# A two-model block on one core: attention drains and score bias rearranged, beginning rebuilt

### What is the reference?

```python
def first_block(x, ...):
    for l in range(2):
        x = hybrid_layer(x, norm_w[l], w_in[l], ...)   # rmsnorm, h @ w_in, four mixers, x + mixed @ w_out
    return rmsnorm(x, final_norm_w)

def rmsnorm(x, g):
    return x * rsqrt(mean(x * x, axis=-1) + 1e-6) * g

def second_block(x, ctx, ...):                         # 256 latent and 256 context tokens
    for l in range(2):
        x, ctx = ffn1(x), ffn1(ctx)                    # modulate, swiglu, residual, layer_norm
        if l == 0: y = even_mixer(...)                 # gated linear attention and MLA, 4 heads each
        else:      y = odd_mixer(...)                  # neighbourhood attention, 16 heads of 64
        x = ffn2(layer_norm(ALPHA * x + g * y))

def neighbourhood_attention(q, k, v, k_ctx, v_ctx, rpb):
    s_nb = q @ k_window * 64**-0.5 + bias(rpb)         # masked 256 x 256 here
    s_cx = q @ k_ctx * 64**-0.5
    p = softmax(concat(s_nb, s_cx))
    return p_nb @ v_window + p_cx @ v_ctx
```

### What was edited?

- X is loaded in two halves on two queues; const follows the first slab. The squares of the second half are made on DVE, and the eight K tiles of squares are added to two before TensorE sums them.
- The three norms of the first model sum the squares with squares as weights and a column of ones as the moving operand, so that variance, root and reciprocal are 128 x 2; two matmuls then copy the result to rows in PSUM, which the scaling reads there.
- Slab 0 is split by halves of its K tiles (one remainder on GpSimd), slab 1 by halves of its columns. The first slab of each layer is taken K tile by K tile for both column halves.
- Even mixer: ScalarE drains the four ukv slabs; the last sum and its squares go by two heads at a time; the last long split moves into the attention. Odd mixer: ScalarE drains the last two slabs. In both, each of the first two scores waits for its own half of PSUM.
- Neighbourhood scores are computed negated. Instead of adding the bias and then taking the maximum over 512, DVE takes the minimum of the context half and then one fused add and minimum over the other half.

```diff
-            ch.after(dve.reciprocal(out, out))
+            dve.reciprocal(out, out).then_inc(ready, 1)
...
-            sp.wait_ge(acts_in, 16)
+            sp.dma_start(X[:, KT // 2:, 0:T], a["x"][:, KT // 2:, :]).then_inc(acts2_in, 16)
...
+                        if START[name] + k == 0:
+                            sp.dma_start(const[:, :], a["const"]).then_inc(const_in, 16)
...
+            pe.wait_ge(drained[1 - last.par], (last.d - 1) // 2 + 1)
             scores(0)
+            pe.wait_ge(drained[last.par], last.d // 2 + 1)
             scores(1)
...
-            act.wait_ge(on["oa_done"], 2)
-            act.activation(W[:, 0:4, :], ev["OA"][:, :, :], ACT.Square).then_inc(on["gq_sq"], 1)
+            for n, h in enumerate((2, 0)):
+                act.wait_ge(on["oa_done"], 2 + n)
+                act.activation(W[:, h:h + 2, :], ev["OA"][:, h:h + 2, :], ACT.Square).then_inc(on["gq_sq"], 1)
             for k in range(7):
-                act_ahead(act, Idx(START["uq"] + k))
+                i = Idx(START["uq"] + k)
+                if k < 6:
+                    act_ahead(act, i)
                 if k == 1:
                     act_root(act, tiny[:, 104:120])
+                if k >= 3:
+                    act.wait_ge(slab_used, i.base + 1)
+                    if k < 5:
+                        mm = act.activation(ml["KN"][:, 2 * (k - 3):2 * (k - 3) + 2, :], banks(i, 2 * T), ACT.Copy)
+                    else:
+                        mm = act.activation(ml["VM"][:, :, 256 * (k - 5):256 * (k - 4)],
+                                            banks(i, 512).rearrange("p a (b n) -> p (a b) n", b=2), ACT.Copy)
+                    mm.then_inc(drained[i.par], 1)
+            act_ahead(act, Idx(START["uq"] + 6))
...
-            dve.tensor_tensor(OA[:, :, :], OA[:, :, :], PS[:, 0:4, :], ALU.add).then_inc(on["oa_done"], 1)
-            dve.wait_ge(on["oa_done"], 2)
-            QN, VM = ml["QN"], ml["VM"]
+            for h in (2, 0):
+                dve.tensor_tensor(OA[:, h:h + 2, :], OA[:, h:h + 2, :], PS[:, h:h + 2, :], ALU.add).then_inc(on["oa_done"], 1)
+            dve.wait_ge(on["oa_done"], 3)
+            QN = ml["QN"]
             for k in range(7):
                 i = Idx(START["uq"] + k)
-                dve_ahead(dve, i)
-                dve.wait_ge(slab_used, i.base + 1)
-                if k < 2:
-                    mm = dve.tensor_copy(QN[:, 2 * k:2 * k + 2, :], banks(i, 2 * T))
-                elif k == 2:
-                    mm = dve.tensor_copy(ml["QR"][:, :, :], banks(i, 2 * T))
-                elif k < 5:
-                    mm = dve.tensor_copy(ml["KN"][:, 2 * (k - 3):2 * (k - 3) + 2, :], banks(i, 2 * T))
-                else:
-                    mm = dve.tensor_copy(VM[:, :, 256 * (k - 5):256 * (k - 4)],
-                                         banks(i, 512).rearrange("p a (b n) -> p (a b) n", b=2))
-                mm.then_inc(drained[i.par], 1)
-
+                if k < 6:
+                    dve_ahead(dve, i)
+                if k < 3:
+                    dve.wait_ge(slab_used, i.base + 1)
+                    dve.tensor_copy(QN[:, 2 * k:2 * k + 2, :] if k < 2 else ml["QR"][:, :, :], banks(i, 2 * T)).then_inc(drained[i.par], 1)
...
+                least, nm = tiny[:, 12 + v % 4:13 + v % 4], tiny[:, v % 4:v % 4 + 1]
+                ch.after(dve.tensor_reduce(least, PS[:, v % 4, T:2 * T], AX, ALU.min))
+                o = PS[:, v % 4, 0:T]
+                dve.tensor_tensor_reduce(out=o, in0=o, in1=od["RPB"][:, h, 3 - 2 * blk:7 - 2 * blk, :].rearrange("p r c -> p (r c)"),
+                                         scale=1.0, scalar=least, op0=ALU.add, op1=ALU.min, accum_out=nm).then_inc(on["n_soft"], 1)
...
+                if k >= 10:
+                    act.wait_ge(slab_used, i.base + 1)
+                    act.activation(od["NV"][:, :, 256 * (k - 8):256 * (k - 7)], banks(i, 512).rearrange("p a (b n) -> p (a b) n", b=2),
+                                   ACT.Copy).then_inc(drained[i.par], 1)
...
-                    mm = dve.tensor_scalar(od["NQ"][:, 2 * (k - 4):2 * (k - 4) + 2, :], banks(i, T), HD ** -0.5, None, ALU.mult)
+                    mm = dve.tensor_scalar(od["NQ"][:, 2 * (k - 4):2 * (k - 4) + 2, :], banks(i, T), -(HD ** -0.5), None, ALU.mult)
...
+                    pool.wait_ge(hi_done, 1)
+                    pool.tensor_tensor(k_half(low(Idx(0)), 1), k_half(raw[:, 0, :], 1), k_half(high(Idx(0)), 1).bitcast(F32), ALU.subtract)\
+                        .then_inc(on["first_lo"], 1)
...
-            act.dma_start(X[:, :, 0:T], a["x"]).then_inc(acts_in, 16)
-            for dst, src in ((const, "const"), (vec, "vec")):
-                act.dma_start(dst[:, :], a[src]).then_inc(consts_in, 16)
+            act.dma_start(X[:, 0:KT // 2, 0:T], a["x"][:, 0:KT // 2, :]).then_inc(acts_in, 16)
+            act.dma_start(vec[:, :], a["vec"]).then_inc(vec_in, 16)
+            act.wait_ge(on["one_set"], 1)
+            act.activation(tiny[:, 122:123], one[:, :], ACT.Sqrt)
...
-                    for n in range(4):
+                    for n in range(2):
                         squares(n)
-                act_root(act, tiny3[:, :])
+                    act.wait_ge(slab_full[0], 16)
+                    act.activation(k_half(high(Idx(0)), 0), k_half(raw[:, 0, :], 0), ACT.Copy).then_inc(on["first_hi"], 1)
+                act_root(act, tiny[:, 120:122])
                 if l == 0:
-                    split_hi(act, Idx(0), SIZE[0])
+                    act.activation(k_half(high(Idx(0)), 1), k_half(raw[:, 0, :], 1), ACT.Copy).then_inc(hi_done, 1)
...
-                if n:
-                    pe.wait_ge(on["rms_in"], n)
-                    pe.matmul(PS[:, 4, 0:T], ones, tiny2[:, :], start=True, stop=False)
-                for k in range(6 if n else 0, KT):
-                    pe.wait_ge(on["sq_ready"], 4 * n + k // 2 + 1)
-                    m = pe.matmul(PS[:, 4, 0:T], ones, b1["MIX"][:, k, :], start=k == 0, stop=k == KT - 1)
+                parts = (b1["MIX"][:, 0, :], b1["MIX"][:, 1, :]) if n == 0 else (tiny2[:, :], b1["MIX"][:, 6, :], b1["MIX"][:, 7, :])
+                for j, part in enumerate(parts):
+                    if n == 0:
+                        pe.wait_ge(on["sq_folded"], 1)
+                    elif j == 0:
+                        pe.wait_ge(on["rms_in"], n)
+                    else:
+                        pe.wait_ge(on["sq_ready"], 4 * n + 4)
+                    for t in range(2):
+                        m = pe.matmul(PS[:, 4 + t, 0:1], part[:, t * P:(t + 1) * P], one[:, :], start=j == 0, stop=j == len(parts) - 1)
                 m.then_inc(on["rms_sum"], 1)
+                if n == 0:
+                    pe.wait_ge(const_in, 16)
+                pe.wait_ge(on["rstd_ready"], n + 1)
+                for t in range(2):
+                    m = pe.matmul(PS[:, 6, t * P:(t + 1) * P], tiny[:, 120 + t:121 + t].broadcast_to([P, P]), ident, start=True, stop=True)
+                m.then_inc(on["rms_rows"], 1)
+
+            def first_slab(i, l):
+
+                slab_begin(pe, i)
+                for k in range(KT):
+                    pe.wait_ge(on["xl_written"], KT * l + k + 1)
+                    if l == 0 and k == KT // 2:
+                        pe.wait_ge(on["first_lo"], 1)
+                    for c in range(2):
+                        o = (c * KT + k) * P
+                        for j, (w, x) in enumerate(((high(i), xh), (high(i), xl), (low(i), xh))):
+                            m = pe.matmul(PS[:, i.par, c * T:(c + 1) * T], w[:, o:o + P], x[:, k, 0:T],
+                                          start=k == 0 and c == 0 and j == 0, stop=k == KT - 1 and j == 2, skip_group_check=True)
+                m.then_inc(slab_used, 1)
...
-                rstd(ch, dve, tiny3[:, :], PS[:, 4, 0:T], D)
+                st = tiny[:, 120:122]
+                inverse_root(ch, dve, st, dve.tensor_scalar(st, PS[:, 4:6, 0], 1.0 / D, EPS, ALU.mult, ALU.add), on["rstd_ready"])
...
+                    dve.tensor_tensor(M[:, 4:8, :], X[:, 4:8, 0:T], X[:, 4:8, 0:T], ALU.mult).then_inc(on["sq_ready"], 2)
+                    dve.wait_ge(on["sq_ready"], 4)
+                    ch.after(dve.tensor_tensor(M[:, 0:4, :], M[:, 0:4, :], M[:, 4:8, :], ALU.add))
+                    dve.tensor_tensor(M[:, 0:2, :], M[:, 0:2, :], M[:, 2:4, :], ALU.add).then_inc(on["sq_folded"], 1)
                 rms(l)
+                if l == 0:
+                    dve.wait_ge(on["first_hi"], 1)
+                    dve.tensor_tensor(k_half(low(Idx(0)), 0), k_half(raw[:, 0, :], 0), k_half(high(Idx(0)), 0).bitcast(F32), ALU.subtract)\
+                        .then_inc(lo_done["dve"], 1)
+                    dve.wait_ge(vec_in, 16)
+                dve.wait_ge(on["rms_rows"], l + 1)
                 def scaled(k):
                     dve.scalar_tensor_tensor(out=M[:, k, :], in0=X[:, k, 0:T], scalar=vcol("norm", l * KT + k),
```

(103 more changed lines are left out.)

7 lines of the change are left out of this document (3 added, 4 removed).

### What did one profiled run look like?

How to read it: one execution, slowest core, us unless ns; L and a number is a source line. 1 busy time by engine, 2 the same in 40 slices (tenths; PEclk the granted TensorE clock), 3 DMA queues, 4 the chain that set the end, 5 groups by cost and what they waited for, 6 DMA issues and landing times. The chain is left out here.

```text
span 2192.4 us, 28716 instructions
## 1 busy us (share of the span) xinstructions
PE 2076.3 (95%) x11984; PEld 1765.8 (81%) x11984; DVE 1375.4 (63%) x2055; ACT 750.4 (34%) x934; POOL 145.0 (7%) x127
## 2 busy tenths in 40 slices
PE   6999998999999898898999999899999989898997
PEld 6978977878887787577878887788888879678997
DVE  5866865776774557546775774555555355676554
ACT  4463464212212434234322212421221242455332
POOL 0410400000002000011000002000000200010001
PEclk9999999999999999999999999999999989999998
DMA  5643644554543210222544543332432333113542
GB/s 207 233 152 121 240 161 154 186 174 169 192 162 117 89 41 6 101 77 96 175 177 176 192 162 116 116 132 100 172 144 85 119 149 128 39 61 139 176 174 86
DMA packets 69210, 301.30 MB, mean 137 GB/s; under 512 B 6112, under 2 KB 24160, under 8 KB 49120
## 3 DMA queue, kind: packets, MB, share of 16 engines
q1 hardware_dynamic: 65712, 289.20, 37.7%
q10 hardware_dynamic: 3376, 10.37, 1.3%
HBM read 298.50 MB, written 1.05 MB: 137 GB/s over the span
## 5 line engine op out<-in xcount | busy, mean ns | idle before, releaser
L379 PE MATMUL PS<-xh,wh 128*128 128x512 f32 (+1 forms) x3740 | 1035.4, 351 | 21.2 <-DVE xl L2102 13.2
L379 PEld LDWEIGHTS PS<-xh,wh 128*128 128x128 f32 x3740 | 680.3, 190 | 115.1 <-DVE rest L344 9.2
L379 PE MATMUL PS<-xl,wh 128*128 128x512 f32 (+1 forms) x2134 | 730.2, 342 | 0.0
L340 ACT ACTIVATE wh<-raw 128x2048 fp32r<-128x2048 f32 (+3 forms) x228 | 390.3, 1713 | 341.9 <-PE PS L379 238.8
L344 DVE TENSOR_TENSOR wh<-raw,wh 128x2048 fp32r<-128x2048 f32 (+3 forms) x188 | 388.4, 2066 | 128.8 <-ACT wh L340 128.4
L379 PEld LDWEIGHTS PS<-xl,wh 128*128 128x128 f32 x2134 | 408.0, 191 | 45.4
L379 PE MATMUL PS<-HH,wh 128*128 128x512 f32 (+1 forms) x1408 | 399.0, 368 | 6.7 <-DVE wh L344 6.6
L379 PEld LDWEIGHTS PS<-HH,wh 128*128 128x128 f32 x1408 | 253.0, 188 | 55.9 <-DVE wh L344 9.0
L838 DVE CUSTOM_DVE_ANT_0 NRM<-SQ,CBR 128x1024 f32<-128x1024 f32 x240 | 283.8, 1219 | 6.1 <-DVE mod L838 0.5
L379 PE MATMUL PS<-HL,wh 128*128 128x512 f32 (+1 forms) x704 | 257.5, 366 | 0.0
L780 ACT ACTIVATE SI<-PS 128x512 f32<-128x512 f32 (+1 forms) x88 | 48.1, 546 | 605.0 <-PE PS L379 576.9
(11 more groups left out here) (336 smaller groups left out, 1885.2 us busy)
## 6 DMA issues: line engine op xcount, KB each, us to landing
raw<-ffi_dram SPq DMA_DIRECT2D x88, 1024.0 KB, 5.0
SQ<-adat_dram SPq DMA_DIRECT2D x120, 512.0 KB, 3.7
raw<-ffo_dram SPq DMA_DIRECT2D x64, 704.0 KB, 4.2
raw<-layer_dram SPq DMA_DIRECT2D x36, 1024.0 KB, 5.0
lent<-layer_dram SPq DMA_DIRECT2D x14, 1024.0 KB, 7.4
raw<-odd_dram SPq DMA_DIRECT2D x12, 1024.0 KB, 4.8
raw<-even_dram SPq DMA_DIRECT2D x9, 1024.0 KB, 4.9
raw<-eout_dram SPq DMA_DIRECT2D x4, 1024.0 KB, 4.9
```

Of the source, the lines that this page charges most:

```text
L340: act.activation(high(i)[:, 0:n], raw[:, i.slot, 0:n], ACT.Copy).then_inc(hi_done, 1)
L379: m = pe.matmul(out, w[rows, o:o + P], x, start=n == 0 and j == 0, stop=n == len(tiles) - 1 and j == 2)
```

### How long did it take before?

| what | value |
|---|---|
| time, median of 3 runs | 2193.74 us (2192.31 to 2195.79) |
| profiled execution, own time | 2194.16 us |
| its span in the trace | 2192.4 us |
| mean granted clock of TensorE | 0.974 |
| TensorE matmul (PE) busy | 2076.3 us, 95% |
| VectorE (DVE) busy | 1375.4 us, 63% |
| ScalarE (ACT) busy | 750.4 us, 34% |
| GpSimd (POOL) busy | 145.0 us, 7% |
| DMA, mean over the span | 137 GB/s |

### What was predicted before the run?

TensorE, 95% busy, was taken to set the pace, with gains only where it waits. Terms of 8 + 5 + 4.5 + 1 + 3 = 21.5 us gave 2172 us; a little left for losses made it 2173 us, range 2165 to 2184.

### What happened to the run time?

Change in run time: -1.1%.

| what | before | after |
|---|---|---|
| time, median | 2194.76 us (2192.31 to 2198.89, 4 runs) | 2171.53 us (2168.49 to 2174.85, 4 runs) |
| ratio to before, 95% interval | | 0.9893 (0.9871 to 0.9914) |
| profiled execution, own time | 2194.16 us | 2174.85 us |
| its span | 2192.4 us | 2173.0 us |
| mean granted clock | 0.974 | 0.972 |

The account below looks back on a forecast made before the run.

Parts of the forecast that it names:

- the K-tile order of layer 1's first slab: Layer 1's first slab, taken K tile by K tile, stops adding its second half behind the paced first: 2 us.
- The sum of 21.5 us: Whole kernel: gains of 8 + 5 + 4.5 + 1 + 3 us, giving 2172 us.
- the term of the beginning: 8 us at the start, plus 5 us together from the two later norms and layer 1's first slab.
- that of the even mixer: Even mixer: ScalarE takes over slab drains, scores start after the even banks, OA sum is halved; 4.5 us.
- I put the first slab matmul near 14 us: Start: first slab then paced by DVE at about 0.85 us per K tile, ending near 21.5; gain 8 us.
- under 1 us: First norm at the start: the copy of rows after the two-column root costs under 1 us.
- The compact root: Root on two columns saves about 1.5 us at each of the two later norms.
- ScalarE takes that over: Even mixer: ScalarE instead of DVE drains slabs, where TensorE waits 5.2 us for the last VM copy; within 4.5 us.
- The odd mixer: Odd entry gives 1 us; neighbourhood pairs save 8 us of DVE, counted as 3 us.
- That TensorE would be the bound: Neighbourhood pairs: TensorE is nearly as busy as DVE, waiting only 7.4 us for NP, so 3 us counted.
- a fused add and minimum at the reciprocal's rate: Neighbourhood pairs: 32 times about 1.05 us more on DVE, 34 us, ending near 2208 us; slower given 0.03.

### Why was the prediction right, and where its terms were not?

The forecast was 2173 us (2165 to 2184) and the time is 2171.5 us. The direction was right, and so were the three places of gain; one smaller item, the K-tile order of layer 1's first slab, gave nothing that the two traces show. The sum of 21.5 us met the measured 23.2 us partly by luck: the term of the beginning was too large and that of the even mixer too small.

**The main cause is TensorE's waits in three places, by the times the most at the start.** With the beginning and the three norms of the first model put back the kernel took 2182.87 us, 11.3 us more; with the even mixer put back 2179.70 us, 8.2 more; with the odd mixer put back 2174.48 us, 3.0 more. Together 22.5 us of the 23.2. (The kernel before took 2194.76 us beside the changed kernel and 2195.52 us beside these three; set against it, they are 10.6, 7.4 and 2.2 us, together 20.2.) Each of these differences carries the spread of a kernel's runs, some 2 to 3 us either way; that the first two are above zero is clear of it, the third is not quite. TensorE's idle, the span less its busy time, does not count matmuls that a low clock makes longer, and says the same more sharply:

| trace | TensorE's idle, us | over the changed kernel, us |
|---|---|---|
| changed kernel | 95.0 | |
| beginning and norms put back | 102.3 | 7.3 |
| even mixer put back | 102.7 | 7.7 |
| odd mixer put back | 100.9 | 5.9 |
| kernel before | 116.1 | 21.1 |

The three add up to 20.9 of the 21.1 us. The first is a low figure for the beginning, as the old first norm keeps TensorE busy for 6.24 us with its sums, and the new one for 1.84 us and 1.20 us of row copies.

**The beginning: 13 us forecast (8 at the start, 5 in the later norms and layer 1), 11.3 measured.** The step "I put the first slab matmul near 14 us", paced by DVE to 21.5 us, failed. It began at 16.06 us, the slab ended at 24.2, and the lead at the second slab's copy was 6.1 us and not 8. Three things are in it. First, the chain between the folded squares and the first scaled tile had items too short or left out: the fold ended at 9.69 us, then came 1.84 us of matmuls that sum the squares and 1.20 us for the copied rows ("under 1 us"), and the scaling began at 13.76 us. Second, the first remainder took 1.12 us rather than 0.41 beside a GpSimd subtraction, and ended 0.28 us after it; in the run that put back the root over 256 columns another DVE subtraction met GpSimd's and grew from 1.21 to 2.81 us. The Trainium skill, "SBUF — State Buffer", section "SBUF: two separate sides", says that a DVE operation with two SBUF inputs and a GpSimd operation that reads SBUF take the shared port pair in turn, each for its whole instruction. The traces agree: GpSimd's subtraction ran from 13.20 to 15.63 us and the remainder from 14.79 to 15.91. Third, the clock: the slab's matmuls ran 0.21 us apart for the first 5 us, at the lower level, after an idle of 2.4 us, so the K tiles took 1.28 us each there and not the 0.85 us forecast for DVE, which could have given one every 0.73 us. The kernel before lost time in the same way, over 3.8 us.

In five traces with the new beginning the second slab's copy began at 28.8 to 30.0 us, in the two with the old one at 35.3 and 36.1 us, and the copy of layer 1's first slab at 183.4 to 184.1 against 192.2 and 193.3 us. That is about 9 us by layer 1 (estimated from the means), and the final norm adds 0.8. What makes 11.3 us out of these 10 is not shown. One part that is seen is clock: in the trace with the beginning put back the even mixer, which is the changed one there, took 84.5 us at a mean granted clock of 0.92, against 80.0 us at 0.98 in the changed kernel.

**The K-tile order of layer 1's first slab: 2 us forecast, 0.1 measured in the two traces.** The step assumed that the second column half was added behind a first half paced by DVE. The two stretches from the first matmul to the copy are nearly equal:

```profile
184.40:193.20 8.80, 8.79 (x49) 8.73 (x50) 6.06 (x14) 5.39 (x8) 0.00 (x0) 0.66 0.00 0
```

```profile
175.30:184.00 8.70, 8.64 (x49) 8.67 (x50) 6.10 (x14) 5.39 (x8) 0.00 (x0) 0.64 0.01 2
```

(before, then after; window, its length, busy us of PE, weight load, DVE, ACT and GpSimd, the granted clock, DMA share, GB/s.) TensorE is busy throughout in both, at a granted clock of 0.66 and 0.64. There was nothing to save by order: the 48 matmuls at that clock are the time. In three other traces with the new order the clock rose earlier in this stretch (granted clock 0.78 to 0.80) and it took 7.3 to 7.5 us; no trace shows the old order at such a clock.

**The compact root: about 1.5 us a norm forecast.** In layer 1 the lead grew from 7.75 us at the variance (180.11 against 172.36 us) to 9.05 at the first matmul, so 1.3 us; from the final norm's variance to its first remainder 3.94 us became 3.15, so 0.8 us. With the root over 256 columns put back in all three norms, and all else as changed, the kernel took 2174.67 us, 3.1 us more. Its trace says more than that: the first slab's matmuls start at 19.42 us against 16.06, and in that a wait for const (0.75 us) and a longer hold beside GpSimd (1.6 us where the changed kernel has 0.7) are side effects. The root's own share of the beginning stays open.

**The even mixer: 4.5 us forecast, 8.2 measured.** The step that failed is the size. Only the 5.2 us wait for the last copy into VM (the values, taken out of PSUM ahead of the scores) was given a size, and from it time was taken off for the moved split. The halved `OA` sum (the two directions of the linear attention) was named without one: its wait went from 2.5 to 1.4 us. A wait of 2.2 us ahead of the rotation matmul, while DVE rescaled `OA`, was not named and went too. From the `OA` sum to the mixer's end TensorE was idle for 13.4 us in both traces with the old mixer and for 5.4 us in the four with the new one, so 8.0 us less, about what the run with the mixer put back lost.

The reason given was wrong as well. "ScalarE takes that over" is not what removed the 5.2 us wait: with the four drains of the ukv slabs back on DVE it stayed away, and the kernel took 2171.08 us, the same time. With the drains and the long split back it took 2176.41 us, and a wait of 2.2 us for that copy came back. What held the last copy was a 2.28 us split queued ahead of it. That the rest of the 5.2 us was a wait for both halves of PSUM is read from that trace, where the first scores start at 900.97 us, before the copy at 904.96 us; the scores' own waits were not undone alone. The drains on ScalarE did remove the wait ahead of the rotation matmul, and with them back TensorE's idle in the mixer was 7.6 us, 2.3 more. In the three traces with a wait of 2.2 us or more for the last copy, the granted clock over the four score matmuls behind it was 0.51 to 0.61, and they took 3.18 to 3.75 us; in the other five traces the first four took 1.88 to 1.99 us.

**The odd mixer: 4 us forecast, 3.0 measured.** That TensorE would be the bound was right. DVE's two rows went from 0.43 + 0.69 to 0.42 + 0.49 us and a read of 0.14 that overlaps the next, so a tile came every 0.87 us and not every 1.08, about 7 us over 32 tiles (an estimate from these rows); the wait for NP fell from 7.4 to 2.9 us, and the entry's wait of 1.4 us went. The size is loose because the clock differs between executions. From the first score matmul to the first output sum the old mixer took 70.0 and 70.2 us at a granted clock of 0.95; the new one took 66.6 us in two traces at 0.95, 64.5 us in three at 1.00, and 67.5 us at 0.92 in the profiled execution of the changed kernel. At the same clock of 0.95 that is 3.5 us for the pairs. The rival, a fused add and minimum at the reciprocal's rate (2208 us), did not come: the fused operation took 0.49 us for 256 columns.

**The lead that fell.** From layer 1 to the final norm the lead of the changed kernel over the kernel before went from 9.05 to 4.59 us in these two traces, without any change in the work. The changed kernel's trace has half-clock stretches there that the other lacks (granted clock 0.70 from 262 to 270 us and 0.76 from 305 to 312 us). The trace with only the even mixer's four drains back on DVE, whose beginning is the same, has neither, and it reached that norm's variance at 333.05 us, a lead of 9.89 us over the kernel before. So one pair of traces can misstate a gain by 5 us in this kernel, and the measured 19.4 us between the two spans is low at least in part for that reason. Why these stretches come in some executions was not tested.

### What carries over to other kernels?

Before moving a copy to an idle engine, look at what stands ahead of it in the queue it leaves, and whether its reader has to wait for all of it: here the longest wait stayed away with the four drains back where they were, and came back in part with one split. A short wait of TensorE can cost more than its length when the matmuls behind it run at the lower clock, and work that starts earlier out of idle may be paced by that clock and not by its producer, as the first slab was here. Price each change by undoing it alone, as a sum that fits may hold errors that cancel; and where the clock differs between executions, compare TensorE's idle beside the time.

### What did the runs show of the hardware?

- A DVE subtraction with both inputs in SBUF is held while GpSimd runs one: 0.41 to 1.12 us and 1.21 to 2.81 us. The scaling with one input in PSUM, in the same stretch, took 0.87 us for two and was not held.
- A reciprocal takes 1.75 us for 256 columns and 0.17 us for 2; an addition of 256 columns 0.43 us.
- A fused add and minimum over 256 columns of PSUM takes 0.49 us and is followed by an accumulator read of 0.14 us.
- The same instructions, with the same idle of TensorE, can take 80.0 us in one execution and 84.5 in another, at a mean granted clock of 0.98 and 0.92.
- The clock record can lack a slow stretch at the start of a trace: in the changed kernel's it begins at 21.1 us and a window from 16 to 21 us reads 1.00, while the matmuls there start 0.21 us apart against 0.12 later.
